# Depthwise taps wholly on the matrix engine, and attention outputs' halves taken one step on

## The diff under test

All eight channel tiles get their taps on TensorE, four at a time: for each group of 32 channels, DMAs within SBUF copy u four times, shifted by 0 to 3 tokens, into four groups of 32 partitions (tile `strips`; 16 DMAs for two channel tiles, three buffers). A matmul then has 128 rows (4 shifts of 32 channels), 32 output columns and 512 tokens, and eight of them, 4 tokens apart, sum up 32 taps (the last has weight zero) for 32 channels. Four such matmuls write the four groups of 32 partitions of a bank. VectorE builds the weights of one channel tile in one instruction. ScalarE reads all eight sums. The tile y now lies on u, and u is padded to 288 instead of 286 tokens.

In the attentions the high half of an output is taken at the start of the next step instead of at the end of its own, and the low half at the end of the next step.

```diff
-PADDED = S + 2 * CONV_PAD
+PADDED = S + 32
+SHIFTED = 2 * PADDED - 4
+STRIP = 32
...
         self.probs_t, self.turned_t, self.lag, self.behind, self.every = probs, turned, lag, behind, every
-        self.steps = len(units) + lag + behind
...
             self.gla.append(s)
         self.cv = dict(u=tile(st, "u_pad", KD * 2 * PADDED).rearrange("p (k s t) -> p k s t", k=KD, s=2),
-                       y=tiles(st, "y", KD, T2), yh=halves(st, "yh", KD, T2),
-                       diag=tiles(st, "diag", 2, 4 * P))
+                       diag=tiles(st, "diag", 2, 32 * STRIP))
+        self.cv["y"] = self.cv["u"].rearrange("p k s t -> p (k s t)")[:, 0:KD * T2].rearrange("p (k t) -> p k t", k=KD)
+        inner = ExitStack()
+        self.cv["strips"] = tile(inner, "strips", 6 * 8 * PADDED).rearrange("p (b n i t) -> p b n i t", b=3, n=2, i=4)
+        inner.close()
...
-DW_DVE = ((0, 1), (2, 3), (4,))
-DW_PE = (5, 6, 7)
-DW_GROUP = 4
...
+        k.conv_slabs = loaded[0] - 1
+        for n in range(KD):
+            if n % 2 == 0:
+                k.order.append(("strips", n // 2))
             bank = take(("dw", n))
-            pe.wait_ge(*k.mix_dve.at(("glu", n // 4)))
-            for j0 in range(0, CONV_W, DW_GROUP):
-                i = DW_PE.index(n) * -(-CONV_W // DW_GROUP) + j0 // DW_GROUP
-                pe.wait_ge(*k.mix_act.at(("diag", i)))
-                for j in range(j0, min(j0 + DW_GROUP, CONV_W)):
-                    ins = nc.tensor.matmul(bank.rearrange("p (s t) -> p s t", s=2),
-                                           c["diag"][:, i % 2, (j - j0) * P:(j - j0 + 1) * P],
-                                           c["u"][:, n, :, j:j + S], start=(j == 0), stop=(j == CONV_W - 1))
-                ins.then_inc(*k.mix_pe.up(("diag", i), *([("dw", n)] if j0 + DW_GROUP >= CONV_W else [])))
-            fill(2, ("dw", n))
+            pe.wait_ge(*k.mix_dve.at(("diag", n)))
+            pe.wait_ge(*k.strips_in[n // 2 % 3].at(n // 2))
+            for r in range(8):
+                for i in range(4):
+                    col = (4 * r + i) * STRIP
+                    strip = c["strips"][:, n // 2 % 3, n % 2, i, :].rearrange("p (s t) -> p s t", s=2)
+                    ins = nc.tensor.matmul(
+                        bank[STRIP * i:STRIP * i + STRIP, :].rearrange("p (s t) -> p s t", s=2),
+                        c["diag"][:, n % 2, col:col + STRIP], strip[:, :, 4 * r:4 * r + S],
+                        start=(r == 0), stop=(r == 7))
+            ins.then_inc(*k.mix_pe.up(("dw", n)))
+            fill(1, ("dw", n))
         bank = take("mean")
-        order = (5, 6, 7, 0, 1, 2, 3, 4)
-        for i, n in enumerate(order):
-            pe.wait_ge(*(k.mix_act if n in DW_PE else k.mix_dve).at(("y", n)))
-            ins = nc.tensor.matmul(bank, k.ones, c["y"][:, n, :], start=(i == 0), stop=(i == KD - 1))
+        for n in range(KD):
+            pe.wait_ge(*k.mix_act.at(("y", n)))
+            ins = nc.tensor.matmul(bank, k.ones, c["y"][:, n, :], start=(n == 0), stop=(n == KD - 1))
         ins.then_inc(*k.mix_pe.up("mean"))
         fill(3, "mean")
         norm("ln", T2)
...
         for i in range(a.steps):
+            if i > a.lag + a.behind:
+                j = i - a.lag - a.behind - 1
+                u, bank = units[j], k.banks.of(("out", tag, j))[:, 0:units[j].width]
+                act.wait_ge(*k.att_pe.at(("out", tag, j)))
+                nc.scalar.activation(u.hi, bank if u.width == P else bank.rearrange("p (e t) -> p e t", e=2),
+                                     ACT.Copy).then_inc(*k.att_act.up(("hi", tag, j)))
             if i < len(units):
                 nk, (_, bias, total, _) = units[i].nk, a.stats(k, i)
                 act.wait_ge(*k.att_dve.at(("max", tag, i)))
...
                     k.banks.give(("turn", tag, j, h), k.att_act.now())
-            if i >= a.lag + a.behind:
-                j = i - a.lag - a.behind
-                u, bank = units[j], k.banks.of(("out", tag, j))[:, 0:units[j].width]
-                act.wait_ge(*k.att_pe.at(("out", tag, j)))
-                nc.scalar.activation(u.hi, bank if u.width == P else bank.rearrange("p (e t) -> p e t", e=2),
-                                     ACT.Copy).then_inc(*k.att_act.up(("hi", tag, j)))
 
     def moba_layer():
...
             sigmoid(k.scr_t[:, 0:4 * T2], 1.0, k.mix_dve.at(("glu bounded", half)), ("glu", half))
-        for n in DW_PE:
-            for j0 in range(0, CONV_W, DW_GROUP):
-                i = DW_PE.index(n) * -(-CONV_W // DW_GROUP) + j0 // DW_GROUP
-                if i > 1:
-                    act.wait_ge(*k.mix_pe.at(("diag", i - 2)))
-                for j in range(j0, min(j0 + DW_GROUP, CONV_W)):
-                    ins = nc.scalar.activation(c["diag"][:, i % 2, (j - j0) * P:(j - j0 + 1) * P], k.ident, ACT.Copy,
-                                               scale=k.vec("w_dw", j * KD + n))
-                ins.then_inc(*k.mix_act.up(("diag", i)))
+        for n in range(KD):
             act.wait_ge(*k.mix_pe.at(("dw", n)))
             nc.scalar.activation(c["y"][:, n, :], k.banks.of(("dw", n)), ACT.Identity, bias=k.vec("b_dw", n)).then_inc(
                 *k.mix_act.up(("y", n)))
...
                 ins.then_inc(*k.att_dve.up(("probs", tag, j)))
-            if i >= a.lag + a.behind:
-                j = i - a.lag - a.behind
+            if i > a.lag + a.behind:
+                j = i - a.lag - a.behind - 1
                 u, bank = units[j], k.banks.of(("out", tag, j))[:, 0:units[j].width]
                 dve.wait_ge(*k.att_act.at(("hi", tag, j)))
                 nc.vector.tensor_tensor(u.lo, bank if u.width == P else bank.rearrange("p (e t) -> p e t", e=2),
...
 
-        def depthwise(chunks, j0, j1):
-            for j in range(j0, min(j1, CONV_W)):
-                for n in chunks:
-                    out = c["y"][:, n, :].rearrange("p (s t) -> p s t", s=2)
-                    event = ("y", n) if j == CONV_W - 1 else ("dw", n, j)
-                    if j == 0:
-                        dve.wait_ge(*k.mix_dve.at(("glu", n // 4)))
-                        nc.vector.tensor_scalar(out, c["u"][:, n, :, 0:S], k.vec("w_dw", n), k.vec("b_dw", n), ALU.mult,
-                                                ALU.add).then_inc(*k.mix_dve.up(event))
-                    else:
-                        dve.wait_ge(*k.mix_dve.at(("dw", n, j - 1)))
-                        nc.vector.scalar_tensor_tensor(out=out, in0=c["u"][:, n, :, j:j + S],
-                                                       scalar=k.vec("w_dw", j * KD + n), in1=out, op0=ALU.mult,
-                                                       op1=ALU.add).then_inc(*k.mix_dve.up(event))
+        def diagonals(n):
+
+            if n > 1:
+                dve.wait_ge(*k.mix_pe.at(("dw", n - 2)))
+            taps = k.vec("w_dw", 32 * n, 32).unsqueeze(2).to_broadcast([P, 32, STRIP])
+            nc.vector.tensor_tensor(c["diag"][:, n % 2, :].rearrange("p (r c) -> p r c", c=STRIP),
+                                    k.con("ident32").unsqueeze(1).to_broadcast([P, 32, STRIP]), taps,
+                                    ALU.mult).then_inc(*k.mix_dve.up(("diag", n)))
 
         product("conv_w_pw1")
         product("conv_w_pw1")
         glu_bounded(0)
         p = begin_product("conv_w_pw1")
-        group(p, 0, mid={0: lambda: glu(0), 1: lambda: depthwise((0, 1), 0, 3), 2: lambda: depthwise((0, 1), 3, 6),
-                         3: lambda: depthwise((0, 1), 6, 9)})
-        p = begin_product("conv_w_pw1")
-        group(p, 0, mid={i: lambda i=i: depthwise((0, 1), 9 + 3 * i, 12 + 3 * i) for i in range(4)})
+        group(p, 0, mid={1: lambda: glu(0), 3: lambda: (diagonals(0), diagonals(1))})
+        product("conv_w_pw1")
         glu_bounded(1)
-        depthwise((0, 1), 21, 27)
         glu(1)
-        depthwise((0, 1), 27, CONV_W)
-        mod_add(("dw", 5))
-        depthwise((2, 3), 0, CONV_W)
-        mod_add(("dw", 6))
-        depthwise((4,), 0, CONV_W)
-        mod_add(("dw", 7))
+        for n in range(KD):
+            if n + 2 < KD:
+                diagonals(n + 2)
+            mod_add(("dw", n))
         dve.wait_ge(*k.mix_act.at("mean"))
...
 
+    def load_strips(m):
+
+        sp.wait_ge(*k.mix_dve.at(("glu", m // 2)))
+        if m >= 3:
+            sp.wait_ge(*k.mix_pe.at(("dw", 2 * (m - 3) + 1)))
+        for i in range(4):
+            src = k.cv["u"][STRIP * i:STRIP * i + STRIP, 2 * m:2 * m + 2].rearrange("p n s t -> p n (s t)")
+            for j in range(4):
+                nc.sync.dma_start(k.cv["strips"][STRIP * j:STRIP * j + STRIP, m % 3, :, i, 0:SHIFTED],
+                                  src[:, :, j:j + SHIFTED]).then_inc(
+                    *k.strips_in[m % 3].up(*([m] if i == j == 3 else []), by=16))
+
     used = {item: at for at, item in enumerate(k.loads)}
     slab_ahead = NRAW + LEAD
...
     def free_at(item):
 
         kind, i = item
+        if kind == "strips":
```

(26 more changed lines are left out.)

## The computation

```python
def conformer_conv(h, w_pw1, b_pw1, w_dw, b_dw, ln_g, ln_b, w_pw2, b_pw2):
    z = h @ w_pw1 + b_pw1
    a, gt = jnp.split(z, 2, axis=-1)
    u = a * jax.nn.sigmoid(gt)
    u = lax.conv_general_dilated(u, w_dw[:, None, :], window_strides=(1,),
                                 padding=[(CONV_PAD, CONV_PAD)],
                                 dimension_numbers=('NWC', 'WIO', 'NWC'),
                                 feature_group_count=D_MODEL) + b_dw
    u = jax.nn.silu(layer_norm(u, ln_g, ln_b))
    return u @ w_pw2 + b_pw2

def sdpa(q, k, v):
    s = jnp.einsum('bkgqd,bksd->bkgqs', q, k).astype(jnp.float32) * ATTN_SCALE
    p = jax.nn.softmax(s, axis=-1).astype(v.dtype)
    return jnp.einsum('bkgqs,bksd->bkgqd', p, v)
```

## Where the time went without the edit

| | before |
|---|---|
| time, median of 3 | 3408.33 us (3405.77 to 3415.62) |
| the profiled execution's own time | 3399.31 us |
| its span | 3397.6 us |
| mean granted TensorE clock | 0.955 |
| TensorE busy | 3084.1 us (91%) |
| VectorE busy | 2154.3 us (63%) |
| ScalarE busy | 1463.0 us (43%) |
| taps on VectorE (L2568), x150 | 102.9 us, 744 ns each |
| taps on TensorE (L1043), x186 | 86.5 us |

### Profiler output for the unedited kernel

How to read it: one execution, slowest core, us unless ns; L and a number is a source line. 1 busy time by engine, 2 the same in 40 slices (tenths; PEclk the granted TensorE clock), 3 DMA queues, 4 the chain that set the end, 5 groups by cost and what they waited for, 6 DMA issues and landing times. The chain is left out here.

```text
span 3397.6 us, 43817 instructions
## 1 busy us (share of the span) xinstructions
PE 3084.1 (91%) x17956; PEld 2549.2 (75%) x17956; DVE 2154.3 (63%) x3267; ACT 1463.0 (43%) x2337; POOL 0.2 (0%) x4
## 2 busy tenths in 40 slices
PE   6899987999988989999898699998978999988899
PEld 5789976789986567888773478887647887765799
DVE  5658767456855656666659476665555767556655
ACT  5446555355645343323333542223563313253544
POOL 0000000000000000000000000000000000000000
PEclk9899989999999999999998799999999999989899
DMA  6455554554553123555330035553103555331455
GB/s 200 131 154 161 176 160 137 169 177 137 165 158 111 44 69 125 165 168 173 118 99 0 26 123 169 179 167 103 56 1 93 176 163 164 110 98 33 130 186 155
DMA packets 226425, 436.09 MB, mean 128 GB/s; under 512 B 14673, under 2 KB 51793, under 8 KB 226225
## 3 DMA queue, kind: packets, MB, share of 16 engines
q1 hardware_dynamic: 223616, 428.83, 40.3%
q10 hardware_dynamic: 2608, 4.46, 0.4%
HBM read 432.19 MB, written 1.05 MB: 128 GB/s over the span
## 5 line engine op out<-in xcount | busy, mean ns | idle before, releaser
L1806 DVE TENSOR_TENSOR wlo_t<-raw_t,whi_t 128x1024 fp32r<-128x1024 f32 (+2 forms) x640 | 753.2, 1186 | 877.9 <-ACT whi_t L1146 876.6
L1146 ACT ACTIVATE whi_t<-raw_t 128x1024 fp32r<-128x1024 f32 (+2 forms) x640 | 652.4, 1027 | 1175.6 <-PE bank L707 1110.6
L705 PE MATMUL bank<-xn_hi,whi_t 128*128 128x256 f32 (+1 forms) x2720 | 919.1, 338 | 90.3 <-DVE xn_lo L2373 34.7
L707 PE MATMUL bank<-xn_hi,wlo_t 128*128 128x256 f32 (+1 forms) x2720 | 902.1, 332 | 0.0
L706 PE MATMUL bank<-xn_lo,whi_t 128*128 128x256 f32 (+1 forms) x2720 | 902.0, 332 | 0.0
L705 PEld LDWEIGHTS bank<-xn_hi,whi_t 128*128 128x128 f32 x2720 | 522.9, 192 | 173.1 <-issue 68.0
L706 PEld LDWEIGHTS bank<-xn_lo,whi_t 128*128 128x128 f32 x2720 | 523.3, 192 | 49.3 <-issue 2.2
L707 PEld LDWEIGHTS bank<-xn_hi,wlo_t 128*128 128x128 f32 x2720 | 522.6, 192 | 49.5
L705 PE MATMUL bank<-mlp_hi,whi_t 128*128 128x512 f32 (+1 forms) x1024 | 373.3, 365 | 0.0
L707 PE MATMUL bank<-mlp_hi,wlo_t 128*128 128x512 f32 (+1 forms) x1024 | 371.4, 363 | 0.0
L706 PE MATMUL bank<-mlp_lo,whi_t 128*128 128x512 f32 (+1 forms) x1024 | 371.3, 363 | 0.0
(11 more groups left out here) (415 smaller groups left out, 4155.1 us busy)
## 6 DMA issues: line engine op xcount, KB each, us to landing
bg_t<-in_w_mod SPq DMA_DIRECT2D x192, 512.0 KB, 4.0
raw_t<-in_w_mlp_in SPq DMA_DIRECT2D x128, 512.0 KB, 4.7
raw_t<-in_w_mlp_out SPq DMA_DIRECT2D x128, 512.0 KB, 4.8
raw_t<-in_ffn_w_up SPq DMA_DIRECT2D x80, 512.0 KB, 4.5
raw_t<-in_gla_w_in SPq DMA_DIRECT2D x48, 512.0 KB, 3.7
raw_t<-in_ffn_w_down SPq DMA_DIRECT2D x44, 512.0 KB, 4.5
raw_t<-in_xattn_wkv SPq DMA_DIRECT2D x32, 512.0 KB, 4.8
raw_t<-in_od_w_in SPq DMA_DIRECT2D x24, 512.0 KB, 4.3
```

The source lines that it names most:

```text
L705: nc.tensor.matmul(out, hi[:, kk - k0, col], x_hi, start=start, stop=False)
L707: ins = nc.tensor.matmul(out, lo[:, kk - k0, col], x_hi, start=False, stop=stop)
L1146: nc.scalar.activation(k.pair[s % NPAIR][0][:, 0:size], k.raw[s % NRAW][:, 0:size], ACT.Copy).then_inc(*k.w_hi.up(s))
L1806: nc.vector.tensor_tensor(lo, k.raw[s % NRAW][:, 0:size], hi.bitcast(F32), ALU.subtract).then_inc(*k.w_lo.up(s))
```

## Expected

TensorE was taken to set the convolution's pace. The convolution was to give 45 us and the attentions zero, so 3363 us against 3408.3 before, range 3338 to 3388, with 0.89 for faster by over 0.3%.

## On the chip

New time over old: 0.9872, so faster.

| | before | after |
|---|---|---|
| time, median | 3408.3 us (3405.77 to 3415.62) | 3365.72 us (3365.01 to 3366.97) |
| ratio, 95% interval | | 0.9872 (0.9855 to 0.9889) |
| span of the profiled execution | 3397.6 us | 3363.7 us |
| granted TensorE clock | 0.955 | 0.958 |
| TensorE busy | 3084.1 us | 3075.3 us |

The kernel became faster by 42.6 us, and the prediction said 45.

A forecast was written before the change was run, and what follows sets the result against it.

The forecast's parts named there:

- Sets of four at 0.87 us, 56 us in all: Convolution on TensorE: four narrow matmuls run side by side, a set costs about 0.87 us, 64 sets about 56 us.
- The 16 us wait for the second gated half goes: Convolution: the first four tiles need only the first gated half, so TensorE goes on at 1778 without its 16 us wait.
- VectorE's taps are worth little by themselves: Convolution: VectorE's taps run beside TensorE's, so taking them away is worth little by itself; no figure given.
- The copies take 7.5 us for two tiles, and waits cost 4 us: Convolution: 2.34 MB at about 310 GB/s takes 7.5 us a pair that TensorE uses for 14; 4 us allowed for waits.
- The attentions sum to zero: Attentions: new loop about as long; up to 6 us lost in the grouped attention, as much gained in the memory attentions.
- Nothing outside the stages that the diff names: Rest of the kernel: unstated assumption that its time stays the same; the prediction has no term for it.

## Looking back

### Why the prediction came out right

The main cause is that a set of four narrow matmuls runs side by side and costs what one full tap did, 0.86 us, so that 64 sets replace 93 taps. TensorE's taps, which ended the convolution's stage, took 56.9 us for all eight channel tiles instead of 91 us for three, and TensorE no longer waits 16 us before them. With the matmuls in an order in which neighbours share their 32 columns, and no other difference, they took 167.6 us and the kernel 3477.94 us (one execution) instead of 3365.72.

The total was forecast at 3363 us and came at 3365.72. Not every term was right; a gain of 9 to 10 us and a loss of 15 to 16 us, neither of them foreseen, took most of each other away.

- *Sets of four at 0.87 us, 56 us in all.* Measured: 0.86 us and 56.9. That four run side by side was read from a modulation step of the kernel before, where eight matmuls of 256 columns that write four groups of 32 partitions take 1.07 us, and it held for twice as many columns. Of the 34 us by which the taps got shorter, some 25 are 64 sets instead of 93 taps at the same price; the others are stretches at half the clock and waits that the old taps had. The Trainium skill, in "TensorE: Matmul & The Clock Gate", Part 3: Packing small matmuls, says that matmuls whose outputs stand in different groups of 32 partitions run concurrently, with a measured 2.38 times for three of them. The trace here agrees: four take the 0.86 us that one takes among others of its own group, and all of them 56.9 us against 167.6 (2.9 times and not 4, as in the slow order, too, matmuls overlapped at each change of group).
- *The 16 us wait for the second gated half goes.* Measured: the first tap starts 0.32 us after the start of the projection's last matmul instead of 15.9, and the granted clock stays at full, 1.00, where it had fallen to half while TensorE waited (0.62 in the mean of that stretch). From the zeroing of u's borders to the last tap the stage shrank by 47.6 us, against 45 forecast: 33.7 in the taps, 15.6 in the wait, less 1.8 because the projection ahead of them got slower.
- *VectorE's taps are worth little by themselves.* Measured: with 145 of VectorE's 155 taps left out the kernel before took 3405.89 us instead of 3407.76, ratio 0.9993 (0.9983 to 1.0003).
- *The copies take 7.5 us for two tiles, and waits cost 4 us.* The size was off in both. The copies were priced by bandwidth alone, but SyncE needed 0.6 us or more to issue each of the 16 transfers, 10.7 to 13.4 us for two tiles, and from the first issue to the last landing 13.3 to 14.4 us passed for the first three pairs and 18.4 for the fourth. TensorE takes 13.7 us to use a pair, so it waited only once, 1.5 us, for the fourth.
- *The attentions sum to zero.* This step failed. The new loop was foreseen (the output's bank is held a step longer, and the next scores need it: those waits came, 27.5 us of them), but it was put at about the old one's length, with up to 6 us lost in the grouped attention and as much gained in the memory attentions. A step of the grouped attention takes 3.14 us in the mean instead of 3.42, and with the attention part alone the kernel took 3397.88 us, 9.9 less than before (ratio 0.9966). The old loop held ScalarE's two exponentials, two copies and the high half one after another, and VectorE's low half and reduction behind them; in the new one the low half, the scores, the reduction and VectorE's small steps follow one another. For scores 512 wide that is about as long as before (3.90 or 3.64 us instead of 3.92), but for scores 256 wide, the kind of step that the forecast had looked at, it is shorter: 2.95 or 2.68 us instead of 3.39. The memory attentions gained nothing: by the starts in both traces each of the two took 8.8 us from its first high half to its last, before and after.
- *Nothing outside the stages that the diff names.* This was taken as given, and it failed too. The 40 columns of constants that the change adds push every tile behind them 160 bytes on, and the 8160 matmuls that stream the normed activations xn start 169.0 instead of 166.1 ns apart. With these columns put elsewhere and all tiles back at their old places the kernel took 3349.9 us, 15.8 less than the change. The kernel before, with its tiles pushed on by 32 bytes and nothing else, took 3420.12 us, 11.9 more.

Summed: 47.6 us from the convolution and 9 to 10 from the attentions, less 15.8 for the place of the tiles, is 41 to 42; measured were 42.6. (1.6 of the 15.8 lie within the convolution's stage, which took 138.6 us instead of 140.2 with the tiles at their old places, and so are counted twice.) That the time came within 3 us of the forecast is partly luck: a gain and a loss that it didn't know were of like size. Without the loss (all tiles at their old places) the kernel took 3349.9 us, without the gain (the attentions as before) 3375.0; the range, 25 us each way, was wide enough for either.

### What to carry to other kernels

Matmuls with few output columns pay when neighbours in the program write different groups of 32 partitions; the order of the loops decides it, and a place in the old trace that already does so shows what a set costs. Steps of a loop can differ in length (3.39 and 3.92 us here), so look at every kind before putting a price on the loop. When a change adds constants, look at what comes to lie behind them: compare the mean duration of matmuls that the diff doesn't touch, and if they have grown, put the addition elsewhere or try other paddings (here a shift of 256 bytes in all gave the loss back, one of 192 didn't). Where the sum of the stages doesn't meet the total, the rest is worth a look even if the total is as forecast.

### What the runs showed of the hardware

A tile's place in SBUF changed the pace of matmuls by 1 to 2%. With all tiles behind the tables shifted by 0 or 256 bytes against xn, the matmuls that stream xn started 166 to 167 ns apart in the mean; with shifts of 32, 160 or 192 bytes 168 to 169 ns, and the kernel lost 12 to 16 us. Most of it is in the matmuls of 512 columns: 228 ns apart without the loss, 231 to 233 with it. Matmuls that stream a tile which moves together with the weights (the MLP's hidden tiles, 371.3 us for 1024 of them) didn't change; nor did the 816 in which xn is loaded and the weights stream (214 to 215.5 ns in all these runs). That suggests the place of the streamed tile relative to the weights, but no run moved only one of them, other shifts weren't tried, and what collides isn't shown. The Trainium skill, in "SBUF — State Buffer", SBUF: two separate sides, says that TensorE's port to SBUF never waits on anyone. How the place of a tile can then cost 12 to 16 us isn't settled by these runs; where the two differ the measurement decides.

A narrow matmul of 512 columns, in a row of others of its own group, cost as much as a full one, though it fills a quarter of the columns: its two instructions started 429 ns apart, like those of a full tap at full clock. When the order went through the groups one after the other, TensorE began the next group's first instructions beside the last four of the group before, and three of a new tile's started ahead of the old tile's last one; so 256 matmuls took 167.6 us instead of the some 220 that 256 times 0.86 us would be.
